# A state-space branch computed in chunks of four positions, with tables built on the chip, instead of pair by pair with scans over all positions

## What was changed

Positions are taken in 64 chunks of four. A table K (per state tile 128x128) gives what the inputs of a chunk do to the outputs of the same chunk, with the skip d added on its diagonal. A table G gives what the four inputs add to the state at the chunk's end; a table Q gives the outputs from the state at the chunk's start. Scans run over the 64 chunk ends alone, 8 state tiles in one instruction, on rotated values; a column of zeros in `decay` restarts them at each tile. The input is gathered in the layout (position in chunk, channel) x chunk by block transposes on VectorE, and the output is brought back the same way, so that positions within `x_hi` and `upad` are placed in another order by strided writes. The tables are built by VectorE and TensorE (powers of the pole times B and C, transposes, small matmuls) a quarter at a time, stored to DRAM by GpSimd and loaded again as unsplit weight chunks of 1 MB, five in each layer. Those of layer 0 are built in its mix stage, between the convolution taps; those of layer 1 between the blocks of the dense SwiGLU of layer 0. GpSimd no longer makes tables or sums. The projection `us` is made token by token. Of the gates' projections two in layer 1 and one in layer 0 now come after the `mean` task.

```diff
 ST = G * NS // P
-PAIRS = ST // 2
+LC = 4
+NC = T // LC
...
+MIX = ([("us",), ("memT",), ("ct",), ("v", 0), ("gx", 0), ("kt", 0), ("v", 1), ("gx", 1), ("kt", 1), ("k", 0, 0), ("k", 0, 1),
+        ("gx", 2), ("kt", 2), ("k", 1, 0), ("gx", 3), ("kt", 3), ("k", 1, 1), ("gt", 0), ("inj",), ("gt", 1), ("y",),
+        ("gt", 2), ("yT",), ("mean",), ("gt", 3)],
+       [("us",), ("v", 0), ("inj",), ("v", 1), ("k", 0, 0), ("k", 0, 1), ("gt", 0), ("y",), ("k", 1, 0), ("k", 1, 1), ("yT",),
+        ("gt", 1), ("mean",), ("gt", 2), ("gt", 3)])
+BUILD_PE = (4, 6, 8, 10)
+BUILD_DVE = (3, 5, 7, 9)
...
+        def turns(V, step, settle, l, j0, count):
...
+            n = 2
+            while n < NC:
+                ch, sh = c[:, :, n // 2:n // 2 + 1], s[:, :, n // 2:n // 2 + 1]
+                wc, ws, x, y, z = (w2[:, 0, k, 0:count].unsqueeze(2) for k in range(5))
+                step(V.tensor_tensor(x, ch, ch, ALU.mult))
+                step(V.tensor_tensor(y, sh, sh, ALU.mult))
+                step(V.tensor_tensor(z, ch, sh, ALU.mult))
+                step(V.tensor_tensor(wc, x, y, ALU.subtract))
+                step(V.tensor_tensor(ws, z, z, ALU.add))
+                c_wc, s_ws, c_ws, s_wc = (ttmp[:, i, 0:count * n].rearrange("p (j n) -> p j n", j=count) for i in range(4))
+                wcb, wsb = wc.to_broadcast([P, count, n]), ws.to_broadcast([P, count, n])
+                step(V.tensor_tensor(c_wc, c[:, :, 0:n], wcb, ALU.mult))
+                step(V.tensor_tensor(s_ws, s[:, :, 0:n], wsb, ALU.mult))
+                step(V.tensor_tensor(c_ws, c[:, :, 0:n], wsb, ALU.mult))
+                step(V.tensor_tensor(s_wc, s[:, :, 0:n], wcb, ALU.mult))
+                step(V.tensor_tensor(c[:, :, n:2 * n], c_wc, s_ws, ALU.subtract))
+                step(V.tensor_tensor(s[:, :, n:2 * n], c_ws, s_wc, ALU.add))
+                settle()
...
+            def x_columns(l, q):
+                need(xq_ready, 1)
+                for r in range(2):
+                    o = begin(("gx", l, q, r))
+                    for j in range(JQ):
+                        ins = pe.transpose(o[:, j * P:(j + 1) * P],
+                                           xq[:, r, j, :, :].rearrange("p s n -> p (s n)"), ident[:, :])
+                    end(ins)
+            def responses(l, q):
+                o = begin(("kt", l, q))
+                need(cq_ready, 1)
+                for j in range(JQ):
+                    for r in range(2):
+                        ins = pe.matmul(o[:, j * P:(j + 1) * P], brep[:, r, j, :, :].rearrange("p s n -> p (s n)"),
+                                        cq[:, r, j, :, :].rearrange("p s n -> p (s n)"), start=(r == 0), stop=(r == 1))
+                end(ins)
...
+                    elif kind == "inj":
+                        need(us_ready, TT)
+                        for jh in range(2):
+                            g_, _, _ = next_chunk()
+                            g_ = g_.rearrange("p (q r j n) -> p q r j n", q=2, r=2, j=JQ)
+                            for r in range(2):
+                                o = begin(("inj", l, jh, r))
+                                for j in range(JH):
+                                    ins = pe.matmul(o[:, j * NC:(j + 1) * NC], g_[:, j // JQ, r, j % JQ, :],
+                                                    u4[:, JH * jh + j, :], start=True, stop=True)
+                                end(ins)
+                    elif kind == "y":
+                        c0, _, _ = next_chunk()
+                        t_, _, _ = next_chunk()
+                        t_ = t_.rearrange("p (j n) -> p j n", j=ST)
+                        for jh in range(2):
+                            o = begin(("y", l, jh))
+                            c_ = c0 if jh == 0 else next_chunk()[0]
+                            c_ = c_.rearrange("p (q r j n) -> p q r j n", q=2, r=2, j=JQ)
+                            need(hs_ready, 2)
+                            for j in range(JH):
+                                oo = o[:, j * NC:(j + 1) * NC]
+                                ins = pe.matmul(oo, t_[:, JH * jh + j, :], u4[:, JH * jh + j, :], start=True, stop=False)
+                                if JH * jh + j == ST - 1:
+                                    ins.then_inc(part_done, 1)
+                                for r in range(2):
+                                    ins = pe.matmul(oo, c_[:, j // JQ, r, j % JQ, :], hs[:, r, JH * jh + j, :],
+                                                    start=False, stop=(r == 1))
+                            end(ins)
+                    elif kind == "yT":
+                        for i in range(2):
+                            need(ytok_ready, 1)
+                            o = begin(("yT", l, i))
+                            for k in range(2):
+                                for t in range(TT):
+                                    c_ = (2 * i + k) * P
+                                    ins = pe.transpose(o[:, (2 * k + t) * P:(2 * k + t + 1) * P], ytok[:, t, c_:c_ + P],
+                                                       ident[:, :])
+                            end(ins)
...
+                        if b == 1:
+                            c_columns(1)
+                        if b in BUILD_PE:
+                            x_columns(1, BUILD_PE.index(b))
+                            responses(1, BUILD_PE.index(b))
...
+            def t_copies(l, q):
+                n = ("kt", l, q)
+                o = result(n).rearrange("p (j d) -> p j d", j=JQ)
+                if l + q > 0:
+                    act.wait_ge(tq_stored, 64 * l + 16 * q)
+                for s in range(LC - 1):
+                    at = slice(32 * s, 32 * s + 32)
+                    nc.scalar.activation(tq[at, :, 32 * (s + 1):P], o[at, :, 32:P - 32 * s], ACT.Copy).then_inc(tq_act, 1)
...
+            def times_powers(dst, x_re, x_im, pw, l, q, conj):
+                jj = slice(JQ * q, JQ * (q + 1))
+                xs = [x[:, jj, :].unsqueeze(2).to_broadcast([P, JQ, LC, 2 * GH]) for x in (x_re, x_im)]
+                ws = [pw[:, r, l * ST + JQ * q:l * ST + JQ * (q + 1), :].unsqueeze(3).to_broadcast([P, JQ, LC, 2 * GH])
+                      for r in range(2)]
+                for r in range(2):
+                    steps.by(V.tensor_tensor(dst[:, r], xs[r], ws[0], ALU.mult))
+                    link(V.tensor_tensor(qtmp, xs[1 - r], ws[1], ALU.mult))
+                    yield_ = V.tensor_tensor(dst[:, r], dst[:, r], qtmp, ALU.subtract if (r == 0) != conj else ALU.add)
+                    if r == 0:
+                        link(yield_)
+                return yield_
+            def x_powers(l, q):
+                last = ("ct", l, 1) if q == 0 else ("gx", l, q - 1, 1)
+                dve.wait_ge(mm_done, AT[last] + 1)
+                b_ = [bd[:, r].rearrange("p j q h -> p j (q h)") for r in range(2)]
+                times_powers(xq, b_[0], b_[1], powx, l, q, False).then_inc(xq_ready, 1)
+                note(xq_ready, 1)
+            def c_powers(l, q):
+                if q == 0:
+                    note(cT_ready, 2)
+                else:
+                    dve.wait_ge(mm_done, AT[("kt", l, q - 1)] + 1)
+                    dve.wait_ge(cq_stored, 64 * l + 16 * q)
+                for r in range(2):
+                    b_ = bd[:, r, JQ * q:JQ * (q + 1)].rearrange("p j q h -> p j (q h)")
+                    steps.by(V.tensor_copy(brep[:, r], b_.unsqueeze(2).to_broadcast([P, JQ, LC, 2 * GH])))
+                times_powers(cq, cT[:, 0], cT[:, 1], powc, l, q, True).then_inc(cq_ready, 1)
+                note(cq_ready, 1)
+            def t_close(l, q):
+                n = ("kt", l, q)
+                o = result(n).rearrange("p (j d) -> p j d", j=JQ)
+                dcol = cols[:, l, ROW_D + JQ * q:ROW_D + JQ * (q + 1)].unsqueeze(2).to_broadcast([P, JQ, 2 * GH])
+                link(V.tensor_tensor(dmat[:, :, :], ident4[:, :].unsqueeze(1).to_broadcast([P, JQ, 2 * GH]), dcol, ALU.mult))
+                if l + q > 0:
+                    dve.wait_ge(tq_stored, 64 * l + 16 * q)
+                note(tq_act, LC - 1)
+                for s in range(LC):
+                    at = slice(32 * s, 32 * s + 32)
+                    steps.by(V.tensor_tensor(tq[at, :, 32 * s:32 * s + 32], o[at, :, 0:32], dmat[at, :, :], ALU.add))
+                settle()
+                free_bank(n)
+                V.sem_inc(tq_ready, 1)
...
+                def gather_u(t):
+                    n = ("us", l, t)
+                    evac(n, V.transpose(u4[:, :, t::TT], o.rearrange("p (j c) -> p j c", j=ST)), us_ready)
...
+                def states(jh):
+                    jj = slice(JH * jh, JH * (jh + 1))
+                    cp, sn = (turn[:, r, jj, :] for r in range(2))
+                    part = lambda i: tp[:, i, :].rearrange("p (j c) -> p j c", j=JH)
+                    n = [("inj", l, jh, r) for r in range(2)]
```

(134 more changed lines are left out.)

592 lines of the change are left out of this document (277 added, 315 removed).

## The program it belongs to

```python
def ssm_branch(u, lam_re, lam_im, log_dt, b_re, b_im, c_re, c_im, d_skip, w_glu):
    uf = u.reshape(bsz, s, SSM_GROUPS, SSM_GROUP)           # s = 256, 32 groups x 16 channels
    dt = jnp.exp(log_dt)[:, None]
    mag = jnp.exp(lr * dt)
    ar, ai = mag * jnp.cos(li * dt), mag * jnp.sin(li * dt) # the pole a, one for each of 32 x 64 states
    ...
    bu_r = jnp.einsum("bsgh,gph->bsgp", uf, bbar_r)
    bu_i = jnp.einsum("bsgh,gph->bsgp", uf, bbar_i)
    # h[t] = a * h[t-1] + bu[t], complex, over the 256 positions
    _, _, h_r, h_i = lax.associative_scan(combine, (a_r, a_i, bu_r, bu_i), axis=1)
    y = (jnp.einsum("bsgp,ghp->bsgh", h_r, c_re)
         - jnp.einsum("bsgp,ghp->bsgh", h_i, c_im) + d_skip * uf)
    y = jax.nn.gelu(y)
    za, zg = jnp.split(y @ w_glu, 2, axis=-1)
    return za * jax.nn.sigmoid(zg)
```

## The kernel as it stood

| | |
|---|---|
| median of 3 runs | 2004.56 us (2003.07 to 2006.22) |
| the profiled execution, its own time | 2006.34 us |
| its span | 2004.5 us |
| mean granted clock of TensorE | 0.952 of full speed |
| PE busy | 1813.9 us (90%) |
| DVE busy | 1623.0 us (81%) |
| ACT busy | 1088.9 us (54%) |
| POOL busy | 294.5 us (15%) |

### Its profile

One profiled execution on the slowest core, in us unless ns is written; L12 is line 12 of the kernel. 1 busy time (PEld: TensorE's weight loads), 2 busy tenths in 40 slices (PEclk: granted clock), 3 DMA queues, 4 the chain that ended last, 5 costly groups with the idle time before them and its releaser, 6 DMA issues.

```text
span 2004.5 us, 27433 instructions
## 1 busy us (share of the span) xinstructions
PE 1813.9 (90%) x8555; PEld 1478.2 (74%) x8555; DVE 1623.0 (81%) x2078; ACT 1088.9 (54%) x1274; POOL 294.5 (15%) x590
## 2 busy tenths in 40 slices
PE   6667789999989667989799999999999999999996
PEld 6436667788878356778688888888888888888885
DVE  6999975555556999754798898988989889898997
ACT  5111244344442111433477777777878778787785
POOL 4722210099400222110100000000000000000000
PEclk9888898999999888989899999999999999999998
DMA  6223253345553323442799999999999999999994
GB/s 211 77 84 125 86 178 127 126 148 189 189 168 105 106 88 122 136 159 87 242 369 353 328 375 320 369 359 328 370 326 369 359 326 375 324 367 361 325 373 156
DMA packets 355167, 480.42 MB, mean 240 GB/s; under 512 B 11628, under 2 KB 295684, under 8 KB 355092
## 3 DMA queue, kind: packets, MB, share of 16 engines
q1 hardware_dynamic: 353536, 476.10, 70.3%
q0 software_dynamic: 736, 2.13, 0.4%
q10 hardware_dynamic: 820, 1.26, 0.2%
HBM read 478.40 MB, written 1.05 MB: 239 GB/s over the span
## 4 chain that ended last, share of the span: by engine, by line
PE 40%; DVE 12%; issue 6%; ACT 2%; DVEq 0%; POOL 0%; POOLq 0%; ACTq 0%
PE ps L723 12%; PE ps L725 12%; PE ps L724 12%; DVE w_lo L639 7%; PE ps L1094 1%; PE ps L1061 1%; DVE a_lo L1912 1%; DVE w_lo L618 1%; DVE arena L1904 1%; DVE arena L1922 0%; ACT w_hi L636 0%; ACT arena L1343 0%; PE ps L1007 0%; PE ps L943 0%; PE ps L726 0%
## 5 line engine op out<-in xcount | busy, mean ns | idle before, releaser
L723 PE MATMUL ps<-w_hi,x_hi 128*128 128x512 f32 x1264 | 510.4, 404 | 99.3 <-DVE w_lo L618 95.3
L724 PE MATMUL ps<-w_lo,x_hi 128*128 128x512 f32 x1264 | 499.6, 395 | 0.0
L725 PE MATMUL ps<-w_hi,x_lo 128*128 128x512 f32 x1264 | 499.5, 395 | 0.0
L639 DVE TENSOR_TENSOR w_lo<-ring,w_hi 128x1024 fp32r<-128x1024 f32 x294 | 344.4, 1225 | 31.7 <-ACT w_hi L636 20.1
L723 PEld LDWEIGHTS ps<-w_hi,x_hi 128*128 128x128 f32 x1264 | 242.7, 192 | 153.8 <-issue 105.3
L618 DVE TENSOR_TENSOR w_lo<-ring,w_hi 128x2048 fp32r<-128x2048 f32 x97 | 225.3, 2333 | 119.9 <-ACT w_hi L615 117.3
L615 ACT ACTIVATE w_hi<-ring 128x2048 fp32r<-128x2048 f32 x97 | 185.8, 1916 | 250.9 <-PE ps L725 160.0
L636 ACT ACTIVATE w_hi<-ring 128x1024 fp32r<-128x1024 f32 x288 | 288.6, 1053 | 21.5 <-PE ps L725 19.0
L725 PEld LDWEIGHTS ps<-w_hi,x_lo 128*128 128x128 f32 x1264 | 241.9, 191 | 52.3
L724 PEld LDWEIGHTS ps<-w_lo,x_hi 128*128 128x128 f32 x1264 | 242.9, 192 | 50.4 <-issue 1.7
L723 PE MATMUL ps<-w_hi,a_hi 128*128 128x512 f32 x696 | 274.2, 394 | 3.3 <-DVE w_lo L618 3.3
(11 more groups left out here) (269 smaller groups left out, 2405.8 us busy)
## 6 DMA issues: line engine op xcount, KB each, us to landing
ring<-in_moe_w_gate_up SPq DMA_DIRECT2D x214, 512.0 KB
trigT<-in_moe_w_gate_up SPq DMA_DIRECT2D x112, 512.0 KB
trigT<-in_moe_w_down SPq DMA_DIRECT2D x40, 1024.0 KB
ring<-in_moe_w_down SPq DMA_DIRECT2D x40, 1024.0 KB
memT<-in_moe_w_gate_up SPq DMA_DIRECT2D x64, 512.0 KB
v<-in_moe_w_gate_up SPq DMA_DIRECT2D x64, 512.0 KB
ring<-in_w_in SPq DMA_DIRECT2D x28, 1024.0 KB
ring<-in_ffn_w_gate_up SPq DMA_DIRECT2D x44, 512.0 KB
```

Of the source, the lines that this page charges most:

```text
L639: self.eng.tensor_tensor(lo, src, hi.bitcast(F32), ALU.subtract).then_inc(low_done[self.who], 1)
L723: pe.matmul(o, hi, w_h, start=start, stop=False)
L724: pe.matmul(o, hi, w_l, start=False, stop=False)
L725: return pe.matmul(o, lo, w_h, start=False, stop=stop)
```

## Measured

Run time went up by 2.2%.

The changed kernel takes 2047.95 us (median of 4 runs, 2046.83 to 2050.28) against 2005.31 us before (4 runs, 2003.07 to 2006.22), a ratio of 1.0216, 95% interval 1.0198 to 1.0234. It is 42.6 us slower. The prediction was 1985 us, with a range to 2022.

The account below looks back on a forecast made before the run. The prediction took VectorE to bound both mix stages and TensorE the dense SwiGLU. It summed 2004.6 - 40 + 8 + 22 = 1995 us, less about 5 us in each layer, to 1985 us, range 1950 to 2022.

Parts of the forecast that it names:

- Layer 1's mix stage gains 40 us: Mix stage of layer 1: VectorE's pair loop gives way to the chunked form, taking 40 us off the path.
- 5 more from the earlier mean and variance: Both layers: the earlier mean and variance, hidden under the last gates, give back about 5 us in each layer.
- TensorE would be the next limit: Layer 1's mix stage: TensorE, at three quarters of VectorE's load, becomes the next limit once VectorE's work falls.
- the 55 us of the forecast: Layer 1's mix stage: VectorE's loop and extras are replaced by about 26 us of work, so 55 us goes.
- Layer 0's mix stage is 8 us slower, less 5: Layer 0's mix stage: table building keeps VectorE level, chain waits add 8 us; hidden mean and variance return about 5.
- The dense SwiGLU is 22 us slower: Dense SwiGLU between the mix stages: 40 transposes and 32 small matmuls add 17 us, late low parts some 5.
- late low parts: Dense SwiGLU: about 75 us of added VectorE work makes low parts come late, costing some 5 us.
- The experts stay as they are: Experts' stage: the prediction's sum has no term for it, so no change was counted there.
- The way to a slower kernel that the prediction named: Layer 0 loses 25 us, layer 1 gains only 25, SwiGLU loses 30: 2025 us; slower by over 0.2% had 0.25.

## Review

### Why the prediction was wrong

The prediction was 1985 us and faster; measured were 2047.95 us and slower. **The main cause: the tables of layer 1 are built between the blocks of a dense SwiGLU that had TensorE full, and that stage grew by 52.1 us, from 196.0 to 248.1, where 22 had been forecast; and the eight experts grew by 21.9 us, where nothing had been forecast, because VectorE's loop over them moved by 58 instructions in its program.** VectorE's share of that build alone cost 38 us of the dense stage, in blocks too short for it. Against these 74 us stand 38.3 us gained in layer 1's mix stage and 6.0 lost in layer 0's.

Step by step:

- *Layer 1's mix stage gains 40 us, and 5 more from the earlier mean and variance.* It gained 38.3 us, from 289.3 to 250.9. That TensorE would be the next limit fits: it is busy 224.69 of 250.91 us after, and VectorE only 162.40. VectorE's load fell by 75.6 us (238.02 to 162.40), more than the 55 us of the forecast; a likely reason is told below. The surplus brought no more than the forecast gain. The 5 us of the mean and variance do not show in the total and were not tried alone.
- *Layer 0's mix stage is 8 us slower, less 5.* It was 6.0 us slower. The size is near, the reason given for it is not what the rows show: VectorE's load was to stay level and waits to be added, but VectorE's load fell (274.23 to 246.54 us), TensorE was busy 11.2 us more (240.87 to 252.08, with 80 more matmul records) and idle 5.2 us less. What made the stage longer was not tried; that 6.0 lies so near 8 less 5 is in part luck.
- *The dense SwiGLU is 22 us slower: 17 for TensorE's small matmuls and 5 for late low parts.* This is the term that was mis-sized. The matmuls took 13.0 us, 0.18 us each for 72, where 0.24 had been counted. The late low parts (VectorE's half of the split weights, which TensorE needs for its next chunk) cost 38 us, not 5: with VectorE's part of the build cut to a sliver and all the rest in place, the stage took 209.9 us instead of 248.1; with three quarters of TensorE's transposes and matmuls of the build left out instead, it still took 245.6. Of the 38 us, 26.0 were idle time of TensorE, and 12.1 went with the granted clock, 0.93 with the lumps and 0.98 without: the same 956 matmul records kept TensorE busy 213.81 us instead of 201.71. The error was to set VectorE's new work against the free time of the whole stage (87 busy of 160 us, so 75 more seemed to fit; it was 62, and did not fit either). The free time was spread evenly: VectorE was busy 24.37 of 44 us in the gate and up blocks and 18.41 of 33 in a down projection with the block beside it. A block took 11.1 to 11.6 us, of which VectorE worked 6, so that it had about 5 us free; the build was put into six of the blocks in lumps of 9 to 11 us, and nothing into the down projections. The three crowded blocks from 436 to 485 us took 16.6, 16.6 and 15.4 us, with VectorE busy 44.96 of 48.50. The six crowded blocks were 36.3 us shorter without VectorE's part, the others hardly at all. The high and low parts have three slots, so the split can run only that far ahead. That the same work in smaller pieces over all blocks would cost less follows from these rows, but was not run.
- *The experts stay as they are.* The sum had no term for them, since their code is the same. They took 1070.7 us instead of 1048.7, 21.9 us more. With 64 waiting instructions at the start of VectorE's program, at a place where it idles, the changed kernel took 2027.61 us instead of 2047.95; with 58 of them the old kernel took 2026.07 us instead of 2006.91, the median of the old kernel's runs on the same chip. With 256 in the changed kernel the loss was back (1071.5 us for the experts). In the kernels that lost, VectorE stood 1.7 to 3.2 us at the loop's jumps for a wait that no semaphore explains, and the queue of instructions carried 68 to 72 packets; in those that did not, 32 to 37.

The Trainium skill, page "Runtime: NRT & Kernel Launch", section "Instruction fetch mechanics", states that most engines (TensorE has more) hold 32 KiB of instructions, two blocks of 16 KiB with 256 instructions each, filled in order, and that a taken branch whose target is in neither block has to wait for a fetch. The runs here agree: a shift of 256 instructions leaves the loss as it was, one of 58 or 64 brings it or takes it away, and at each of the seven jumps back the queue of instructions, q14, brings four packets of 8 KB, 32 KB, before VectorE goes on or shortly after.

By this rule a loop of 292 instructions lies in two blocks or in three, depending on its start, and only in three must it be fetched again. Counted from instruction 0, that comes out the wrong way round: the loop that starts at 1523 (no loss) would lie in three blocks and the one at 1581 (loss) in two. As an estimate from the page's 256 and the starts of the five places that were run (1471, 1523, 1581, 1645 and 1837), blocks that begin at 46 to 80 past a multiple of 256, in this count, fit all of them: then only the starts 1581 and 1837, the two with the loss, give three. The traces point there: in the straight part of the changed kernel q14's packets come at 190.6, 283.8, 385.4 and 449.5 us, when VectorE stands at instructions 443, 572, 702 and 829, so one for about 128 instructions and every second one near 60 past a multiple of 256. Why the blocks are offset was not looked into, and that the cause is this very rule, and not another that also repeats after 256, is what the page says and the runs only fit.

The way to a slower kernel that the prediction named, at 2025 us, had a crowded VectorE in the SwiGLU with 30 us; it also had a loss of 25 us in layer 0 and a gain of only 25 in layer 1, neither of which came, and nothing for the experts. Without both losses (the sliver of a build and the loop elsewhere) the kernel took 1989.4 us, where the kernel before took 2010.73 on that chip. That is close to the forecast, but that kernel leaves out the work whose price was wrong, so it does not vindicate it.

### What to carry to other kernels

Before moving work into the slack of an engine, look at how the slack is cut up: compare the length of one lump with the free time of one block, not the sum of the work with the free time of the stage. When a change adds or removes instructions ahead of a loop on VectorE, compare the time of one turn of that loop before and after; if it rose with an idle "issue" at the jump and more instruction packets, try a few dozen waiting instructions in an idle place ahead of it: here 64 gave 20 us of 2048 back, and 256 did not.

### What the runs showed of the hardware beyond that

The same tap of the convolution took VectorE 702 ns on average in layer 1 before, and 477 ns after:

```profile
L495 DVE SCALAR_TENSOR_TENSOR arena<-arena,taps 128x256 f32<-128x256 f32 x120 | 78.3, 702 | 1.7 <-DVE arena L1588 1.7
```

```profile
L542 DVE SCALAR_TENSOR_TENSOR arena<-arena,taps 128x256 f32<-128x256 f32 x120 | 48.5, 477 | 0.0
```

The median over both layers was nearly the same, 472 and 476 ns; before, the longest took 1509 ns. The long ones stand where GpSimd makes its sums for the pair: of the 120 taps of layer 1, the 35 that overlap such a sum took 1265 ns on average, and of the other 85 none took over 480. Three taps here take 3.27 us, where nine of them in a row took 3.65 us after:

```profile
702.11 3.27 DVE L495 SCALAR_TENSOR_TENSOR arena<-arena,taps 128x256 f32<-128x256 f32 x3
702.26 1.44 POOL L2046 TENSOR_TENSOR arena<-arena 128x512 f32<-128x512 f32 x1 [9.92 <-DVE arena L1634]
703.67 1.44 POOL L2047 TENSOR_TENSOR arena<-arena 128x512 f32<-128x512 f32 x1
```

So the taps beside GpSimd's sums cost VectorE 120 x 0.225 = 27 us in layer 1's mix stage, and with the sums this went away; it is enough to explain why VectorE's load fell by 20.6 us more than forecast. It was read from the traces and not tried alone. The Trainium skill, page "SBUF — State Buffer", section "SBUF: two separate sides", states that VectorE with two inputs from SBUF and GpSimd share a pair of ports that one of them holds for a whole instruction while the other waits; the 1.44 us of GpSimd's sums against the 1.5 us of the slowest taps agree with it.
